# Late modulation weights in 16 transfers of 1 MB instead of 32 of 512 KB

**Trace summary.** One profiled execution on the slowest core, in us unless ns is written; L12 is line 12 of the kernel. 1 busy time (PEld: TensorE's weight loads), 2 busy tenths in 40 slices (PEclk: granted clock), 3 DMA queues, 4 the chain that ended last, 5 costly groups with the idle time before them and its releaser, 6 DMA issues.

```text
span 292.0 us, 3010 instructions; the slowest of 8 cores (287.5 to 292.0 us)
## 1 busy us (share of the span) xinstructions
PE 230.5 (79%) x1096; PEld 133.7 (46%) x1096; DVE 146.5 (50%) x247; ACT 86.9 (30%) x166; POOL 83.5 (29%) x66
## 2 busy tenths in 40 slices
PE   0264978989999879599974966797759999998572
PEld 0054866856557668366652644443222333432120
DVE  0579989967925899779363595452120000000002
ACT  1724233342348223541340653464130000000000
POOL 4021545444672588525340024433000000000000
PEclk9999997798999999989999799999977999999998
DMA  6999885499999998998998699999999999999991
GB/s 146 303 349 346 260 280 192 178 360 301 327 349 301 327 319 219 310 312 237 237 272 245 189 313 329 339 348 334 346 348 352 340 341 343 330 315 341 333 364 41
DMA packets 18800, 86.28 MB, mean 295 GB/s; under 512 B 2347, under 2 KB 2987, under 8 KB 12896
## 3 DMA queue, kind: packets, MB, share of 16 engines
q1 hardware_dynamic: 15304, 78.92, 82.1%
q10 hardware_dynamic: 2712, 4.54, 4.8%
q0 software_dynamic: 768, 2.62, 4.2%
HBM read 85.25 MB, written 0.30 MB: 293 GB/s over the span
## 4 chain that ended last, share of the span: by engine, by line
PE 34%; DMA 33%; DVE 21%; issue 4%; POOL 3%; ACT 2%; SPq 1%; POOLq 0%; DVEq 0%
DMA ring_a<-ada_l_dram 14%; PE ps L1266 11%; DMA ringz<-dn_dram 11%; DVE acc_l L756 7%; DVE acc_e L703 5%; PE ps L988 5%; DMA xs<-xT_dram 4%; DMA ring_a<-ada_e_dram 4%; PE ps L998 3%; PE ps L1064 3%; PE ps L1222 2%; PE ps L1011 2%; POOL L L454 2%; PE ps L978 1%; PE ps L1282 1%
## 5 line engine op out<-in xcount | busy, mean ns | idle before, releaser
L756 DVE SCALAR_TENSOR_TENSOR acc_l<-ring_a,silc,acc_l 128x1024 f32<-128x1024 f32 x28 | 45.3, 1616 | 14.8 <-DMA ring_a<-ada_l_dram 12.9
L406 POOL TENSOR_TENSOR wlo<-wraw,whi 128x512 fp32r<-128x512 f32 (+1 forms) x17 | 31.6, 1862 | 51.1 <-ACT whi L482 51.1
L988 PE MATMUL ps<-whi,hhi 128*128 128x512 f32 x96 | 41.9, 436 | 3.9 <-ACT mod L580 3.3
L988 PE MATMUL ps<-wlo,hhi 128*128 128x512 f32 x96 | 39.4, 410 | 0.0
L988 PE MATMUL ps<-whi,hlo 128*128 128x512 f32 x96 | 39.4, 410 | 0.0
L482 ACT ACTIVATE whi<-wraw 128x512 fp32r<-128x512 f32 (+1 forms) x17 | 12.4, 732 | 43.8 <-PE ps L988 40.0
L988 PEld LDWEIGHTS ps<-whi,hhi 128*128 128x128 f32 x96 | 19.2, 200 | 11.9 <-ACT mod L580 3.7
L936 DVE TENSOR_TENSOR actn<-ps,sil 128x512 f32<-128x512 f32 (+1 forms) x3 | 1.9, 648 | 42.8 <-ACT sil L662 42.8
L454 POOL TENSOR_TENSOR L<-L,rg 128x512 f32<-128x512 f32 x12 | 12.8, 1073 | 35.4 <-DVE rg L842 22.5
L988 PEld LDWEIGHTS ps<-whi,hlo 128*128 128x128 f32 x96 | 19.2, 200 | 4.6
L988 PEld LDWEIGHTS ps<-wlo,hhi 128*128 128x128 f32 x96 | 19.4, 202 | 3.6
(11 more groups left out here) (191 smaller groups left out, 390.7 us busy)
## 6 DMA issues: line engine op xcount, KB each, us to landing
ring_a<-ada_l_dram SPq DMA_DIRECT2D x32, 512.0 KB, 7.9
ring_a<-ada_e_dram SPq DMA_DIRECT2D x4, 1024.0 KB, 12.1
main<-wq_dram SPq DMA_DIRECT2D x4, 1024.0 KB, 8.2
main<-w_dram SPq DMA_DIRECT2D x4, 1024.0 KB, 10.3
main<-wo_dram SPq DMA_DIRECT2D x4, 1024.0 KB, 19.9
main<-gu_dram SPq DMA_DIRECT2D x4, 1024.0 KB, 20.6
main<-dn_dram SPq DMA_DIRECT2D x4, 1024.0 KB, 28.0
wraw<-wkv_dram SPq DMA_DIRECT2D x8, 384.0 KB, 5.2
```

Of the source, the lines that this page charges most:

```text
L406: nc.gpsimd.tensor_tensor(wlo[:, w % 2, 0:n], raw_slot(w), whi[:, w % 2, 0:n].bitcast(F32), ALU.subtract).then_inc(s_wlo, 1)
L756: ins = STT(a_, w_, s_, a_, ALU.mult, ALU.add)
L988: mm = MM(bank[:, :], H[h][:, kk, P * t:P * t + P], W[w][:, w_ % 2, c0:c0 + 512], start=(kk == 0 and i == 0), stop=(kk == KD - 1 and i == 2))
```

**Starting point.**

| | us |
|---|---|
| median of 3 runs | 294.9 (292.03 to 296.97) |
| span of the profiled core 1, the slowest of its execution | 292.0 |
| the profiled execution's own time | 292.03 |
| spans of the eight cores | 287.5 to 292.0 |
| TensorE busy | 230.5 |
| VectorE busy | 146.5 |
| late steps (line 756, x28) busy | 45.3 |
| VectorE's idle time just before line 756 | 14.8, of which 12.9 until a late transfer landed |
| a late transfer of 512 KB, issue to landing, median | 7.9 (3.8 to 16.1) |
| an early transfer of 1 MB into the same ring, issue to landing, median | 12.1 |

**Reference program.**

```python
mod = jax.nn.silu(c) @ w_ada[l] + b_ada[l]            # (1, 1024) @ (1024, 6144)
sh_m, sc_m, gt_m, sh_f, sc_f, gt_f = jnp.split(mod, 6, axis=-1)
h = rmsnorm(x, g_mix[l]) * (1.0 + sc_m[:, None]) + sh_m[:, None]
...
x = x + gt_m[:, None] * (mix @ w_out[l])
h = rmsnorm(x, g_ffn[l]) * (1.0 + sc_f[:, None]) + sh_f[:, None]
gate, up = jnp.split(h @ w_gu[l], 2, axis=-1)
x = x + gt_f[:, None] * ((jax.nn.silu(gate) * up) @ w_down[l])
```

**Patch.** Late weights come as 16 transfers of 1 MB, one for each place of 1 MB, with 8 KB in each partition instead of 4 KB. Transfer `i` of 2 and above waits until both steps on its place are done; VectorE waits for a transfer once, ahead of its first step. There are two semaphores instead of four. Places, steps, bytes and the order of SyncE's other issues stay, but for the small `offset` loads, which stand behind the whole 1 MB transfer instead of its second half.

```diff
-        late_slot = lambda h: ring_a[:, h // 2 % 2, D * (h % 2):D * (h % 2) + D]
+        late_slot = lambda i: ring_a[:, i % 2, :]
...
-        s_al = [sem(f"ada_l{i}_in") for i in range(4)]
+        s_al = [sem(f"ada_l{i}_in") for i in range(2)]
...
-            def late(h):
-
-                if h < 4:
-                    sp.wait_ge(s_ec, KD * (5 + h // 2))
+            def late(i):
+
+                if i < 2:
+                    sp.wait_ge(s_ec, KD * (5 + i))
                 else:
-                    sp.wait_ge(s_lc, h - 3)
-                sp.dma_start(late_slot(h), ada_l[h // 2, :, D * (h % 2):D * (h % 2) + D]).then_inc(s_al[h % 4], 16)
+                    sp.wait_ge(s_lc, 2 * (i - 1))
+                sp.dma_start(late_slot(i), ada_l[i]).then_inc(s_al[i % 2], 16)
...
-            for h in range(4):
-                late(h)
+            for i in range(2):
+                late(i)
             for j in range(4, 8):
                 mainw(j)
-            for h in range(4, 4 * KD):
-                late(h)
-                if h % KD == 5 and h < 3 * KD:
-
-                    offset(h // KD + 1)
+            for i in range(2, 2 * KD):
+                late(i)
+                if i % 4 == 2 and i < 12:
+
+                    offset(i // 4 + 1)
...
                 for c in range(2):
                     h = 2 * i + c
                     k = h % KD
-                    dve.wait_ge(s_al[h % 4], 16 * (h // 4 + 1))
-                    w_ = late_slot(h)
+                    if c == 0:
+                        dve.wait_ge(s_al[i % 2], 16 * (i // 2 + 1))
+                    w_ = late_slot(i)[:, D * c:D * c + D]
```

**Predicted.** The prediction took the kernel to be bound by the ring of late modulation weights: 5.2 us for later hand-back plus 1.3 us at the last wait, 6.5 us on 294.9, gave 301.4, rounded to 301.5 us; range 294 to 309 us.

**Effect.** Change in run time: +2.2%.

| | before | changed |
|---|---|---|
| median, us | 295.42 (292.03 to 296.97, 4 runs) | 300.0 (298.48 to 301.19, 4 runs) |
| ratio, 95% interval | | 1.0219 (1.0172 to 1.0266) |
| profiled execution's time, and its span, us | 292.03, 292.0 (core 1) | 301.19, 299.3 (core 7) |
| means over the eight cores: | | |
| first late transfer behind the compression weights issued, us | 86.6 | 86.5 |

The ratio leaves out disturbed runs, in which the cores of one die (four of the eight) are slower than the others, and the medians don't, so it is not the quotient of the medians. The means are those of the profiled execution; "late" waits are counted from the first late transfer in the table to 20 us after the first FFN transfer.

The account below looks back on a forecast made before the run.

Parts of the forecast that it names:

- The ring bounds the stage: Around the change, from 88.87 us, the chain of waits runs through four flights of late modulation weights, so their ring bounds the kernel.
- The later hand-back costs four steps of 1.3 us, 5.2 us: In the ring, a transfer waits for two steps, so each of four flights starts about 1.3 us later: 5.2 us.
- Waiting for the whole megabyte costs one step, 1.3 us, at the last flight: At VectorE's last late wait, both steps come after the wait instead of one before it: 1.3 us more.
- Fewer, larger transfers give nothing on this chain: On the late-weight chain, 16 issues instead of 32 gain nothing, as SyncE mostly waits there.
- The shift reaches the end: Behind the last late transfer, in-order SyncE issues the FFN weights, a fixed number of bytes, so the 6.5 us reaches the end.
- rows of 8 KB and fewer bytes in flight absorb the later start: In the late flights, less DMA crowding and longer rows offset the delay: about 295 us; chance of within 2% 0.42.

**Why the outcome was forecast, and where the sum was wrong.**

**What was measured, and its cause.** The change made the kernel 2.2% slower (1.0219, interval 1.0172 to 1.0266; in a second comparison 1.0195). The late modulation weights reach VectorE through a ring of 2 MB. The main cause is that this ring of four places of 512 KB became a ring of two places of 1 MB: a place is refilled only after two steps, and the first step waits for the whole megabyte. With these two waits put into the old kernel, its 32 transfers kept, it was 3.7% slower (1.0368, interval 1.0277 to 1.0459). The larger transfers gave 1.8% of that back: 299.53 us against 304.96 us on one chip. The net 2% is the difference of two effects.

**"The ring bounds the stage."** Held. Between the first late transfer behind the compression weights and the first FFN issue the cores took 79.3 us after 74.1, with the DMA engines' busy share down from 0.95 to 0.85 and the rate from 283 to 262 GB/s, while the 28 late steps took what they had taken (45.9 us after 45.3).

**"The later hand-back costs four steps of 1.3 us, 5.2 us."** The mechanism held, the sum under it did not. With the later hand-back alone the kernel was 2.6% slower (interval 1.1 to 4.1%) and the stage 80.8 us, 6.7 more than in the kernel before. Of the four flights on the old chain the first was not held by a step: it went out at 86.6 us before and at 86.5 us after, so the count should have been three, or 3.9 us. A step is 1.28 us only at its shortest; the 28 took 1.62 us on average (45.3 / 28). And counting the flights on the old chain misses that a slower ring puts new flights on it: from 86 to 190 us the chains of the eight cores held 24 flights of late weights that a step waited for in the kernel before, 32 with the later hand-back alone and 33 in the changed kernel. That 5.2 came near 6.7 was luck: one flight too many stood in for those that were missing.

**"Waiting for the whole megabyte costs one step, 1.3 us, at the last flight."** This step failed in size. With that wait alone the kernel was 1.8% slower (interval 0.8 to 2.8%) and the stage 79.3 us, 5.2 more, four times what was forecast. It was charged once, at the last late wait of the old trace, but it acts on every refill: in the program the step that starts late also ends late and frees its place late. Even that wait was no guide: on the profiled core of the changed kernel the same pair of steps waited for no transfer, and the wait sat one pair earlier with 6.42 us.

**"Fewer, larger transfers give nothing on this chain."** This step failed. With equal waits they gave back 5.4 us. The argument looked only at SyncE, which mostly waits, and not at what a refill takes. There, with 32 transfers, the second half of a place is issued after the first, and an issue took 0.43 us (median); an estimate for four refills on the chain is 1.7 us. Longer rows and the smaller number of transfers may share the gain: with 1 MB transfers in pieces of 4 KB the stage took 82.1 us, between 79.0 with rows of 8 KB and 84.4 with 32 transfers, but on another chip. That run's time (1.018, interval 1.000 to 1.037) leaves the split open.

So it was luck that the forecast sum of 6.5 us came near the measured 4.6 us (medians) or 6.2 us (mean spans): two errors had opposite signs. The two waits together cost about 10.3 us of stage (84.4 less 74.1, from profiles of two comparisons) instead of 6.5, and 5.4 came back that had been counted as nothing.

**"The shift reaches the end."** Held. The first FFN transfer went out 5.2 us later, and the cores' mean span was 6.2 us longer. The 1.0 us behind that point is no steady cost: in a second profile of the changed kernel the rest took 128.2 us, as it did before (128.3).

**The rival, "rows of 8 KB and fewer bytes in flight absorb the later start."** One half was real, but not enough: larger transfers with longer rows brought 5.4 us back of 10.3. The other half found no support: with the later hand-back alone, which leaves fewer bytes in flight and keeps rows of 4 KB, the stage grew by 6.7 us.

The Trainium skill, page "DMA: Bandwidth & Descriptors", section "Bandwidth", advises transfers of 1 MiB and more. The traces agree as far as equal waits go, and show what it cost here: in a ring of only two such places the coarser waits cost more than the transfers gained.

**What to carry to other kernels.**

When a ring of fixed size bounds a stage, fewer and larger places can lose even if every byte and every step stays: a place is then refilled after more steps and used after more bytes, which cost 3.7% here for two places of 1 MB instead of four of 512 KB. Such a wait acts at every turn of the ring, so charge it per refill and look for new flights on the chain, not only for those that stand on the old one. Transfer size and wait size are two changes: try each by itself, for here they had opposite signs.

**What the runs showed of the hardware.**

- A transfer into 64 neighbouring partitions is poorly served. With 32 transfers of 512 KB to half of the partitions instead of to all 128, both with the coarser waits, the cores moved 224 GB/s instead of 254 from 90 to 160 us, at a DMA share of 0.97 instead of 0.88 (means of eight cores), and the kernel took 319.94 us instead of 304.96.
- The flight of a transfer grew much less than its size. On one chip and with equal waits, a late transfer of 1 MB took 7.2 us from issue to landing and one of 512 KB, issued in pairs, 6.7 us (means of the eight cores' medians). With 1 MB in pieces of 4 KB it was 7.8 us, on another chip.
